# Value and gate units of six blocks of a state-space output projection: 512-column matmuls into pairs of banks, halves summed by two engines

## The chip, the cores and the metric

The kernel runs on one core of one Trainium2 chip. The metric is the device time of one execution in microseconds (us); less is better. TensorE (PE) multiplies, VectorE (DVE), ScalarE (ACT) and GpSimd (POOL) do the elementwise work, and SyncE (SP) issues nearly all of the DMA transfers.

## The reference, cut to what matters

The kernel is a two-layer trunk on 256 tokens of width 1024. Each layer is half a SwiGLU feed-forward (FFN), a mixer, and half an FFN again, each with a residual and an RMS norm ahead of it. Layer 0's mixer is a diagonal state-space model, layer 1's is stick-breaking attention. The change touches the end of the state-space mixer, after its output `y`:

```
z = jax.nn.gelu(y).astype(h.dtype)
val, gate = jnp.split(z @ w_out, 2, axis=-1)     # w_out: 1024 x 2048
return val * jax.nn.sigmoid(gate)
...
h = h + mixed
h = h + 0.5 * swiglu_ffn(rms_norm(h, ffn2_norm[layer]), ffn2_w_in[layer], ffn2_w_out[layer])
```

## The kernel before, in words

**Layout.** Everything is held transposed: 128 channels on the partitions, 256 tokens in the free dimension, so a width of 1024 is eight blocks (KB = 8). Weights come from one stream of 342 units of 128x1024 float32 (512 KB each). A unit of columns is the 1024x128 slice of a matrix that gives one block of 128 output channels, cut into eight 128x128 pieces.

**Precision.** A product of float32 values is made from three products of rounded halves: high weights by high activations, high by low, low by high. So each weight unit passes through ACT (`split_hi`, L364: high part) and DVE (`split_lo`, L803: the rest). Each unit has a slot in a ring of three raw buffers and in a ring of four split ones. `split_after(n)` splits unit n+4; its ACT part waits until PE has finished unit n, since it takes that unit's slot. SP loads the next raw unit into a slot when DVE has made the low part of the unit that was there (L313).

**Two ways to multiply a unit.** `output_unit` and `column_unit` go through `three` (L1294): for each of eight pieces, three matmuls of 256 columns (L1299, L1300, L1301), which all add into the same 256 columns of PSUM. `wide_unit` (L1311), used by most of the FFN units, makes eight matmuls of 512 columns (L1314): the high weights times high and low activations, which lie next to each other, into the two halves of a PSUM bank. Eight matmuls of 256 columns (L1317) then add low weights times high activations to the first half. The two halves of the bank have to be added afterwards, outside PE.

**The stage around the change.** The output projection has eight blocks `cb`, each with a value unit and a gate unit: units 2cb and 2cb+1 of the stage, called U0 to U15 here; the next FFN's first two units are U16 and U17, its next two U18 and U19. The activations are `m_hi` and `m_lo`. Blocks 0 and 1 are woven into the end of the state-space work by `value_gate` (L1681). Blocks 2 to 7 are a plain loop on PE (L1755), value in columns 0 to 255 and gate in columns 256 to 511 of bank `gu[cb % 2]`. Each engine has one program in order:

- ACT (L642): `norm_block(2, cb-1)`, that is the scaled block of the next norm (L496) and, for every second block, a square of two blocks (L510); then `split_after` for unit U(2cb); a wait for both units of the block; the sigmoid of the gate (L647); `split_after` for U(2cb+1).
- DVE (L1136): the low split for U(2cb); value times sigmoid (L1141); add to the residual `x` (L1144); the low split for U(2cb+1); `low_part(2, cb-1)` (L943), the low part of the next norm's block.
- POOL adds the squares (L1940), three additions in all.
- PE, after block 7, starts the next FFN at once (`ffn_first(1, ...)`, L1438): `two_units` (L1321) takes eight steps kb, each of six matmuls, and step kb waits for block kb's low part (`g_ready`). Then `squares` (L1411) waits for POOL's last addition, and then come the two units of `ffn_second`.

Of the kernel before, what the change touches and what calls it, by code (L numbers as in the profile page):

```python
# [31 lines left out]
ALU = mybir.AluOpType  # L32
ACT = mybir.ActivationFunctionType

P = 128
SEQ = 256
# [64 lines left out]
def trunk(nc, x_in, gains, last_gain, wstream, lam_re, lam_im, log_dt, b_re, b_im, c_re, c_im, skip, out):  # L101
    with ExitStack() as ctx:
        def sb(name, shape, dt=F32):
            return ctx.enter_context(nc.sbuf_tensor(name, shape, dt))

        def sem(name):
            return ctx.enter_context(nc.semaphore(name))
# [29 lines left out]

        with nc.sbuf_tensor("low_part", [P, 4096], F32) as low:
            pass
        m_hi = sb("m_hi", [P, KB, SEQ], F32R)  # L140
        m_lo = sb("m_lo", [P, KB, SEQ], F32R)
        with nc.sbuf_tensor("s5_memory", [P, 26 * 1024], F32) as arena:
            pass
        state_in = [low[:, :].rearrange("p (a s) -> p a s", a=PAIRS),
# [16 lines left out]

        state_im = arena[:, 24576:25600].rearrange("p (k a c) -> p k a c", k=2, a=QP)
        own_u = arena[:, 25600:26624].rearrange("p (k t n) -> p k t n", k=2, t=2)
        mod = tmp[:, :, :, :].rearrange("p a b t -> p (a b t)").rearrange("p (k n) -> p k n", k=4)


# [61 lines left out]
        m_hi_ready, m_ready = sem("m_hi_ready"), sem("m_ready")  # L228
        z_reduced, neg_ready = sem("z_reduced"), sem("neg_ready")
        sg_ready, mix_read = sem("sg_ready"), sem("mix_read")  # L230
        rcol_done, rcol_ready, v_ready = sem("rcol_done"), sem("rcol_ready"), sem("v_ready")
        att_const, qk_ready, logits_done = sem("att_const"), sem("qk_ready"), sem("logits_done")
        az_ready, ez_ready, ln_ready = sem("az_ready"), sem("ez_ready"), sem("ln_ready")
# [14 lines left out]
        def turned_z(q):  # L248

            return acc[:, q, :].rearrange("p (j t c) -> p t c j", j=STEPS, t=2)  # L250

        def kept_bank(d):

# [102 lines left out]
        def _(act):  # L356
# [233 lines left out]
            def s5_mixer():  # L590
                b = S5_BASE
                def inputs(q):
                    act.wait_ge(unit_done, b + 2 * q + 2)
                    if q == 0:
                        act.wait_ge(rot_ready, 1)
                    if q >= 2:
                        act.wait_ge(u_moved, q - 1)
                    act.activation(own_u[:, q % 2].rearrange("p t (j c) -> p t c j", j=STEPS),
                                   acc[:, q, :].rearrange("p (t c j) -> p t c j", t=2, j=STEPS),
                                   ACT.Copy).then_inc(u_copied, 1)  # L600

                inputs(0)
                root_by_steps(1)
                split_after(b)
                split_after(b + 1)
                split_after(b + 2)
                inputs(1)
                split_after(b + 3)
                split_after(b + 4)
                inputs(2)  # L610
                split_after(b + 5)
                split_after(b + 6)
                inputs(3)
                split_after(b + 7)

                def gelu(q):
                    act.wait_ge(y_done, q + 1)
                    act.activation(z_of(q), acc[:, q, :].rearrange("p (i j h) -> p j i h", i=4, j=STEPS),
                                   ACT.Gelu_apprx_tanh).then_inc(z_ready, 1)

                def round_z(q):
                    act.wait_ge(z_turned, q + 1)
                    act.activation(m_hi[:, 2 * q:2 * q + 2, :].rearrange("p t (c j) -> p t c j", j=STEPS),
                                   turned_z(q), ACT.Copy).then_inc(m_hi_ready, 2)

                def low_z(q):
                    act.wait_ge(z_reduced, q + 1)
                    act.activation(m_lo[:, 2 * q:2 * q + 2, :].rearrange("p t (c j) -> p t c j", j=STEPS),
                                   turned_z(q), ACT.Copy).then_inc(m_ready, 2)

                gelu(0)
                gelu(1)
                round_z(0)
                round_z(1)
                gelu(2)
                low_z(0)
                low_z(1)
                round_z(2)
                gelu(3)
                round_z(3)  # L640
                act.preload_act_table(ACT.Sigmoid)
                for cb in range(KB):  # L642
                    if cb:
                        norm_block(2, cb - 1)
                    split_after(b + KB + 2 * cb)
                    act.wait_ge(unit_done, b + KB + 2 * cb + 2)
                    act.activation(tmp[:, cb % 2, 2, :], gu[:, cb % 2, SEQ:2 * SEQ],  # L647
                                   ACT.Sigmoid).then_inc(sg_ready, 1)
                    split_after(b + KB + 2 * cb + 1)
                norm_block(2, KB - 1)  # L650

            def attention():
# [138 lines left out]
        def _(dve):  # L791
# [319 lines left out]
            def s5_mixer():  # L1111
                b = S5_BASE
                root_by_steps(1)
                s5_scale_u(0)
                split_after(b)
                split_after(b + 1)
                s5_scan(0)
                s5_scale_u(1)
                s5_state(0)
                split_after(b + 2)  # L1120
                split_after(b + 3)
                s5_scan(1)
                s5_scale_u(2)
                s5_state(1)
                split_after(b + 4)
                s5_scan(2)
                s5_scale_u(3)
                s5_state(2)
                s5_scan(3)
                s5_state(3)  # L1130
                split_after(b + 5)
                s5_low(2)
                split_after(b + 6)
                split_after(b + 7)
                s5_low(3)
                for cb in range(KB):  # L1136
                    split_after(b + KB + 2 * cb)
                    dve.wait_ge(sg_ready, cb + 1)
                    if cb >= 2:
                        dve.wait_ge(x_ready, KB + cb - 1)  # L1140
                    dve.tensor_tensor(tmp[:, cb % 2, 3, :], gu[:, cb % 2, 0:SEQ], tmp[:, cb % 2, 2, :],  # L1141
                                      ALU.mult).then_inc(mix_read, 1)
                    dve.wait_ge(mix_read, cb + 1)
                    dve.tensor_tensor(x[:, cb, :], x[:, cb, :], tmp[:, cb % 2, 3, :], ALU.add).then_inc(x_ready, 1)  # L1144
                    split_after(b + KB + 2 * cb + 1)
                    if cb:
                        low_part(2, cb - 1)
                low_part(2, KB - 1)
# [144 lines left out]
        def _(pe):  # L1293
# [14 lines left out]
                if kbs[-1] == KB - 1:  # L1308
                    last.then_inc(unit_done, 1)

            def wide_unit(bank, s):  # L1311

                for kb in range(KB):
                    pe.matmul(bank.rearrange("p (r t) -> p r t", r=2), w_hi[:, s, P * kb:P * kb + P],  # L1314
                              g_both[:, :, kb, :], start=kb == 0, stop=False, skip_group_check=True)
                for kb in range(KB):
                    last = pe.matmul(bank[:, 0:SEQ], w_lo[:, s, P * kb:P * kb + P], g_hi[:, kb, :], start=False,  # L1317
                                     stop=kb == KB - 1, skip_group_check=True)
                last.then_inc(unit_done, 1)

# [117 lines left out]
            def ffn_first(n, norm_index):  # L1438
# [1 line left out]
                if n:  # L1440
                    pe.wait_ge(gu_scaled, NF * n)
                if n == 1:
                    pe.wait_ge(mix_read, KB - 1)
                if n == 3:
                    pe.wait_ge(x_ready, 5 * KB - 1)
                if n:
# [19 lines left out]
            def ffn_second(n):  # L1466

                g = gate_unit(FFN_BASE[n], 1)
                if n:
                    pe.wait_ge(gu_scaled, NF * n)  # L1470
                if n == 1:
                    pe.wait_ge(mix_read, KB)
                if n == 3:
                    pe.wait_ge(x_ready, 5 * KB)
                pe.wait_ge(lo_ready, g + 1)
                column_unit(first_bank(n, 1)[:, 0:SEQ], g % RING)
                pe.wait_ge(lo_ready, g + 2)
                column_unit(first_bank(n, 1)[:, SEQ:2 * SEQ], (g + 1) % RING)
                if n in KEPT:
                    return  # L1480
                pe.wait_ge(lo_ready, g + 3)
                pe.wait_ge(hlo_ready, NF * n + 1)
                if n == 3:
                    pe.wait_ge(x_copied, 2)
                    pe.wait_ge(x_copied_dve, 2)
                down_unit(n, (g + 2) % RING, 0, first=True)
# [213 lines left out]
            def s5_mixer():  # L1700
# [53 lines left out]
                value_gate(1, late, PASSES, last=True)  # L1754
                for cb in range(2, KB):  # L1755
                    n = b + KB + 2 * cb
                    pe.wait_ge(mix_read, cb - 1)
                    for r in range(2):
                        pe.wait_ge(lo_ready, n + r + 1)
                        output_unit(gu[:, cb % 2, SEQ * r:SEQ * (r + 1)], (n + r) % RING)  # L1760

            def output_unit(dst, s):

# [437 lines left out]
```

## Time and profile before

| what | value |
|---|---|
| median of three timed executions | 1003.06 us |
| the three | 1001.39, 1003.06, 1003.19 us |
| profiled execution, span from first to last instruction | 999.6 us |
| median less the span (what lies around it) | 3.46 us |
| PE busy, share of the span | 987.1 us, 99% |
| DVE busy | 744.5 us, 74% |
| ACT busy | 571.2 us, 57% |
| POOL busy | 114.4 us, 11% |

The profile is of one execution, which has no time of its own but the span; launch and end lie around it. Times in rows count from the span's start. A matmul's duration includes its passage through the array, and matmuls overlap, so the rate of PE is read from one start to the next. The same goes for ACT and DVE, whose next instruction may start up to 0.1 us before the end that is shown for the one ahead of it. The stage of the change lies between 267 and 323 us.

### The profile page before, as it was taken

The page shows a single profiled execution, that of the slowest core. Times are in us where ns is not written, and L with a number is a line of the kernel's source. Part 1 is how long each engine was busy: PE and PEld are TensorE (multiplying, and loading weights), DVE is VectorE, ACT ScalarE, POOL GpSimd, SP SyncE. Part 2 cuts the span into 40 slices and gives each one's busy share as a digit, 9 for nine tenths or more (in the row PEclk, how much of TensorE's full clock was granted, in tenths as well). Part 3 has the DMA queues.
Part 4 walks back from the last instruction along what each step waited for, and adds up shares of the span by engine and source line. Part 5 has one row for each costly group of instructions (what it writes and reads, how often), then busy time and mean ns, then how long its engine had stood idle before and what let it go on. Part 6 is the DMA issues. An engine that isn't in the chain of part 4 may idle for free.

```text
span 999.6 us, 19015 instructions
## 1 busy us (share of the span) xinstructions
PE 987.1 (99%) x7304; PEld 904.0 (90%) x7304; DVE 744.5 (74%) x922; ACT 571.2 (57%) x794; POOL 114.4 (11%) x144
## 2 busy tenths in 40 slices
PE   8999999999999999999999999999999999999997
PEld 8999999989999888888898888888899898888886
DVE  5789986889976777777687777776566587666666
ACT  7444447573365655555465555555599765555555
POOL 4854138100001000000010000001000010000000
PEclk9999999999999999999999999999999999999999
DMA  7555555443075565666646666566544256655563
GB/s 253 192 174 183 170 177 164 149 132 121 23 218 184 183 196 185 190 183 191 196 148 214 189 188 190 184 180 193 186 126 125 85 154 218 190 192 188 190 190 108
DMA packets 49049, 172.57 MB, mean 173 GB/s; under 512 B 6097, under 2 KB 6097, under 8 KB 48977
## 3 DMA queue, kind: packets, MB, share of 16 engines
q1 hardware_dynamic: 48544, 170.99, 54.3%
q8 instruction: 54, 0.88, 0.4%
q10 hardware_dynamic: 432, 0.55, 0.2%
q14 instruction: 19, 0.15, 0.0%
HBM read 170.47 MB, written 1.05 MB: 172 GB/s over the span
## 4 chain that ended last, share of the span: by engine, by line
PE 73%; DVE 13%; POOL 6%; ACT 4%; issue 4%; DMA 1%; SPq 0%; DVEq 0%; POOLq 0%; ACTq 0%
PE mx L1314 11%; PE gu L1314 11%; PE mx L1317 6%; PE gu L1317 6%; PE acc L1356 4%; PE gu L1299 4%; PE gu L1300 4%; PE gu L1301 4%; DVE w_lo L803 4%; PE acc L1360 2%; PE gu L1356 2%; PE mx L1356 2%; PE acc L1343 2%; PE acc L1345 2%; PE acc L1347 2%
## 5 line engine op out<-in xcount | busy, mean ns | idle before, releaser
L803 DVE TENSOR_TENSOR w_lo<-raw,w_hi 128x1024 fp32r<-128x1024 f32 x258 | 324.3, 1266 | 91.0 <-ACT w_hi L364 90.4
L364 ACT ACTIVATE w_hi<-raw 128x1024 fp32r<-128x1024 f32 x259 | 270.5, 1052 | 80.8 <-DMA raw<-wstream_dram 22.3
L1299 PE MATMUL gu<-g,w_hi 128*128 128x256 f32 x560 | 161.4, 288 | 1.5 <-DVE g L943 1.3
L1300 PE MATMUL gu<-g,w_hi 128*128 128x256 f32 x560 | 158.4, 283 | 0.0
L1301 PE MATMUL gu<-g,w_lo 128*128 128x256 f32 x560 | 158.4, 283 | 0.0
L1314 PE MATMUL mx<-g,w_hi 128*128 128x512 f32 x480 | 119.9, 392 | 0.0
L1314 PE MATMUL gu<-g,w_hi 128*128 128x512 f32 x464 | 116.2, 392 | 0.0
L1299 PEld LDWEIGHTS gu<-g,w_hi 128*128 128x128 f32 x560 | 107.3, 192 | 2.3 <-issue 1.5
L1300 PEld LDWEIGHTS gu<-g,w_hi 128*128 128x128 f32 x560 | 107.4, 192 | 0.1
L1301 PEld LDWEIGHTS gu<-g,w_lo 128*128 128x128 f32 x560 | 107.3, 192 | 0.0
L1314 PEld LDWEIGHTS mx<-g,w_hi 128*128 128x128 f32 x480 | 87.0, 189 | 16.0
L1314 PEld LDWEIGHTS gu<-g,w_hi 128*128 128x128 f32 x464 | 83.8, 188 | 15.6
L374 ACT ACTIVATE tmp<-tmp 128x256 f32<-128x256 f32 x68 | 28.4, 418 | 108.8 <-DVE tmp L813 86.6
L1940 POOL TENSOR_TENSOR ssq<-ssq,tmp 128x512 f32<-128x512 f32 x12 | 18.5, 1538 | 583.6 <-ACT tmp L510 583.6
L877 DVE TENSOR_TENSOR w_lo<-raw,w_hi 128x1024 fp32r<-128x1024 f32 x58 | 70.8, 1223 | 16.2 <-ACT w_hi L479 16.2
L1317 PEld LDWEIGHTS mx<-g,w_lo 128*128 128x128 f32 x480 | 65.5, 190 | 4.7
L1317 PEld LDWEIGHTS gu<-g,w_lo 128*128 128x128 f32 x464 | 63.2, 190 | 4.7
L1317 PE MATMUL mx<-g,w_lo 128*128 128x256 f32 x480 | 66.9, 282 | 0.0
L479 ACT ACTIVATE w_hi<-raw 128x1024 fp32r<-128x1024 f32 x57 | 60.0, 1053 | 11.1 <-PE mx L1317 5.1
L1317 PE MATMUL gu<-g,w_lo 128*128 128x256 f32 x464 | 64.6, 282 | 0.0
L820 DVE TENSOR_TENSOR tmp<-tmp 128x256 f32<-128x256 f32 x88 | 40.5, 460 | 12.3 <-ACT tmp L374 11.6
L1299 PE MATMUL acc<-h_hi,w_hi 128*128 128x256 f32 x168 | 48.4, 288 | 0.1
(309 smaller groups left out, 1927.1 us busy)
## 6 DMA issues: line engine op xcount, KB each, us to landing
raw<-wstream_dram SPq DMA_DIRECT2D x318, 512.0 KB, 3.7
x<-x_in_dram SPq DMA_DIRECT2D x4, 256.0 KB, 5.9
raw<-wstream_dram SPq DMA_DIRECT2D x3, 256.0 KB, 5.7
out_dram<-x_tok SPq DMA_DIRECT2D x3, 256.0 KB, 2.0
gain_row<-last_gain_dram SPq DMA_DIRECT2D x1, 512.0 KB, 4.4
raw<-wstream_dram ACTq DMA_DIRECT2D x1, 256.0 KB, 4.6
s_memory<-b_re_dram SPq DMA_DIRECT2D x1, 256.0 KB, 4.6
s_memory<-b_im_dram SPq DMA_DIRECT2D x1, 256.0 KB, 5.2
```

The costliest lines, as they stand in the source:

```text
L364: act.activation(weights(unit)[0], raw[:, s_raw, :], ACT.Copy).then_inc(hi_ready, 1)
L374: act.activation(tmp[:, f % 2, 2, :], tmp[:, f % 2, 0, :], ACT.Silu).then_inc(silu_ready, 1)
L479: act.activation(w_hi[:, n0 % RING, :], raw[:, n0 % RAW, :], ACT.Copy).then_inc(hi_ready, 1)
L803: dve.tensor_tensor(lo, raw[:, n % RAW, :], hi.bitcast(F32), ALU.subtract).then_inc(lo_ready, 1)
L820: dve.tensor_tensor(tmp[:, m, 3, :], tmp[:, m, 2, :], tmp[:, m, 1, :], ALU.mult).then_inc(h_ready, 1)
L877: dve.tensor_tensor(w_lo[:, n0 % RING, :], raw[:, n0 % RAW, :], w_hi[:, n0 % RING, :].bitcast(F32), ALU.subtract).then_inc(lo_ready, 1)
L1299: pe.matmul(dst, a, hi, start=start, stop=False, skip_group_check=check)
L1300: pe.matmul(dst, a, lo, start=False, stop=False, skip_group_check=check)
L1301: return pe.matmul(dst, b_, hi, start=False, stop=stop, skip_group_check=check)
L1314: pe.matmul(bank.rearrange("p (r t) -> p r t", r=2), w_hi[:, s, P * kb:P * kb + P], g_both[:, :, kb, :], start=kb == 0, stop=False, skip_g ...
L1317: last = pe.matmul(bank[:, 0:SEQ], w_lo[:, s, P * kb:P * kb + P], g_hi[:, kb, :], start=False, stop=kb == KB - 1, skip_group_check=True)
L1356: pe.matmul(kept_bank(d).rearrange("p (i t) -> p i t", i=2), w_hi[:, s, at:at + P], h_kept[:, 2 * p + r, :, :], start=p == 0 and r == 0, s ...
```

## The change

Blocks 2 to 7 use `wide_unit` for both units. Each unit now takes a whole bank, so a block takes a pair of banks, and `mix_banks` deals out pairs of the eight: `mx`, the first half of `acc`, its second half, `gu`, `mx`, the first half of `acc`. `m_hi` and `m_lo` become two parts of one tensor, so that a matmul can read both. The halves are summed in two steps: ACT copies the upper halves of both banks to SBUF (`mixed`, in memory that the stage no longer uses), and DVE adds the lower halves to the copy. Sigmoid and product then read `mixed` and not PSUM. In ACT's program the second `split_after` of a block moves between the copy and the sigmoid; in DVE's it moves from behind the addition to `x` to between the sum and the product. PE's wait for the block before the last (`mix_read`) is replaced by waits for the pair's former readers, and the next FFN waits for block 6's sum. Blocks 0 and 1 are as before.

```diff
-        m_hi = sb("m_hi", [P, KB, SEQ], F32R)
-        m_lo = sb("m_lo", [P, KB, SEQ], F32R)
+        m_both = sb("m", [P, 2, KB, SEQ], F32R)
+        m_hi, m_lo = m_both[:, 0], m_both[:, 1]
...
+        mixed = arena[:, 25600:26624].rearrange("p (k r t) -> p k r t", k=2, r=2)
...
+        def mix_banks(cb):
+
+            return mx if cb in (2, 6) else gu if cb == 5 else acc[:, 2:4, :] if cb == 4 else acc[:, 0:2, :]
...
                     split_after(b + KB + 2 * cb)
                     act.wait_ge(unit_done, b + KB + 2 * cb + 2)
-                    act.activation(tmp[:, cb % 2, 2, :], gu[:, cb % 2, SEQ:2 * SEQ],
-                                   ACT.Sigmoid).then_inc(sg_ready, 1)
-                    split_after(b + KB + 2 * cb + 1)
+                    if cb >= 2:
+                        if cb >= 4:
+                            act.wait_ge(mix_read, cb - 1)
+                        act.activation(mixed[:, cb % 2], mix_banks(cb)[:, :, SEQ:2 * SEQ],
+                                       ACT.Copy).then_inc(mix_copied, 1)
+                        split_after(b + KB + 2 * cb + 1)
+                        act.wait_ge(mix_summed, cb - 1)
+                        gate = mixed[:, cb % 2, 1, :]
+                    else:
+                        gate = gu[:, cb, SEQ:2 * SEQ]
+                    act.activation(tmp[:, cb % 2, 2, :], gate, ACT.Sigmoid).then_inc(sg_ready, 1)
+                    if cb < 2:
+                        split_after(b + KB + 2 * cb + 1)
...
                     split_after(b + KB + 2 * cb)
+                    value = gu[:, cb % 2, 0:SEQ]
+                    if cb >= 2:
+                        dve.wait_ge(mix_copied, cb - 1)
+                        dve.tensor_tensor(mixed[:, cb % 2], mix_banks(cb)[:, :, 0:SEQ], mixed[:, cb % 2],
+                                          ALU.add).then_inc(mix_summed, 1)
+                        value = mixed[:, cb % 2, 0, :]
+                        split_after(b + KB + 2 * cb + 1)
+                        dve.wait_ge(mix_summed, cb - 1)
                     dve.wait_ge(sg_ready, cb + 1)
                     if cb >= 2:
                         dve.wait_ge(x_ready, KB + cb - 1)
-                    dve.tensor_tensor(tmp[:, cb % 2, 3, :], gu[:, cb % 2, 0:SEQ], tmp[:, cb % 2, 2, :],
+                    dve.tensor_tensor(tmp[:, cb % 2, 3, :], value, tmp[:, cb % 2, 2, :],
                                       ALU.mult).then_inc(mix_read, 1)
                     dve.wait_ge(mix_read, cb + 1)
                     dve.tensor_tensor(x[:, cb, :], x[:, cb, :], tmp[:, cb % 2, 3, :], ALU.add).then_inc(x_ready, 1)
-                    split_after(b + KB + 2 * cb + 1)
+                    if cb < 2:
+                        split_after(b + KB + 2 * cb + 1)
                     if cb:
                         low_part(2, cb - 1)
...
-            def wide_unit(bank, s):
+            def wide_unit(bank, s, both=g_both):
...
                 if n == 1:
-                    pe.wait_ge(mix_read, KB - 1)
+                    pe.wait_ge(mix_summed, KB - 3)
...
-                if n == 1:
-                    pe.wait_ge(mix_read, KB)
...
                 for cb in range(2, KB):
                     n = b + KB + 2 * cb
-                    pe.wait_ge(mix_read, cb - 1)
+                    if cb == 2:
+                        pe.wait_ge(inflow_read, 4)
+                        pe.wait_ge(sum_ready, 2)
+                        pe.wait_ge(root_ready, 2)
+                    elif cb == 5:
+                        pe.wait_ge(mix_read, 2)
+                    elif cb >= 6:
+                        pe.wait_ge(mix_summed, cb - 5 if cb == 6 else 2)
                     for r in range(2):
                         pe.wait_ge(lo_ready, n + r + 1)
-                        output_unit(gu[:, cb % 2, SEQ * r:SEQ * (r + 1)], (n + r) % RING)
+                        wide_unit(mix_banks(cb)[:, r, :], (n + r) % RING, m_both)
```

## Rows read from the trace of the kernel before

**Rows 1.** The page: busy time and share of the span.
```profile
PE 987.1 (99%) x7304; PEld 904.0 (90%) x7304; DVE 744.5 (74%) x922; ACT 571.2 (57%) x794; POOL 114.4 (11%) x144
```

**Rows 2.** Busy time by stretch: PE, PEld, DVE, ACT, POOL, granted clock, DMA share, GB/s.
```profile
200.00:220.00 20.00, 18.65 (x155) 18.30 (x154) 17.26 (x26) 13.98 (x24) 0.13 (x1) 1.00 0.48 156
282.00:325.00 43.00, 43.00 (x359) 42.80 (x358) 31.75 (x41) 25.32 (x37) 5.98 (x10) 1.00 0.65 196
```

**Rows 3.** Timeline of PE, output stage to squares: start, duration, what.
```profile
282.51 0.39 PE L1299 MATMUL gu<-m_hi,w_hi 128*128 128x256 f32 x1
...
316.79 0.28 PE L1299 MATMUL gu<-g,w_hi 128*128 128x256 f32 x1
...
321.10 0.35 PE L1299 MATMUL gu<-g,w_hi 128*128 128x256 f32 x1
...
322.60 0.59 PE L1413 MATMUL mx<-ssq,ones 128*128 128x256 f32 x2
```

**Rows 4.** Timeline of PE, wide units and first use of hidden blocks.
```profile
329.21 2.00 PE L1314 MATMUL mx<-g,w_hi 128*128 128x512 f32 x8
331.05 1.11 PE L1317 MATMUL mx<-g,w_lo 128*128 128x256 f32 x8
332.00 2.00 PE L1314 MATMUL mx<-g,w_hi 128*128 128x512 f32 x8
...
334.79 2.02 PE L1356 MATMUL acc<-h_kept,w_hi 128*128 128x512 f32 x8
```

**Rows 5.** Timeline of ACT; idle time before an instruction and its releaser in brackets.
```profile
288.58 1.06 ACT L364 ACTIVATE w_hi<-raw 128x1024 fp32r<-128x1024 f32 x1 [0.88 <-DMA raw<-wstream_dram]
...
296.62 0.62 ACT L510 ACTIVATE tmp<-x 128x512 f32<-128x512 f32 x1
297.17 1.06 ACT L364 ACTIVATE w_hi<-raw 128x1024 fp32r<-128x1024 f32 x1
...
318.32 0.51 ACT L496 ACTIVATE g<-x,gain 128x256 fp32r<-128x256 f32 x1
318.74 0.62 ACT L510 ACTIVATE tmp<-x 128x512 f32<-128x512 f32 x1
```

**Rows 6.** Timeline of DVE.
```profile
289.68 1.22 DVE L803 TENSOR_TENSOR w_lo<-raw,w_hi 128x1024 fp32r<-128x1024 f32 x1 [1.23 <-ACT w_hi L364]
290.82 0.42 DVE L1141 TENSOR_TENSOR tmp<-gu,tmp 128x256 f32<-128x256 f32 x1
291.27 0.42 DVE L1144 TENSOR_TENSOR x<-x,tmp 128x256 f32<-128x256 f32 x1
291.61 1.22 DVE L803 TENSOR_TENSOR w_lo<-raw,w_hi 128x1024 fp32r<-128x1024 f32 x1
292.75 0.48 DVE L943 SCALAR_TENSOR_TENSOR g<-x,gain,g 128x256 fp32r<-128x256 f32 x1
```

**Rows 7.** What ACT waited for, 282 to 325: us in total, times, longest.
```profile
ACT w_hi L364 <- DMA raw<-wstream_dram: 3.2, 5, 1.1
```

**Rows 8.** Timeline of ACT: a copy of the same shape in the FFN.
```profile
348.97 0.60 ACT L428 ACTIVATE tmp<-mx 128x512 f32<-128x512 f32 x1 [0.25 <-PE mx L1317]
349.47 1.05 ACT L364 ACTIVATE w_hi<-raw 128x1024 fp32r<-128x1024 f32 x1
```

**Rows 9.** Timeline of DVE: a sum of the same shape in the FFN.
```profile
337.20 0.68 DVE L856 TENSOR_TENSOR tmp<-mx,tmp 128x512 f32<-128x512 f32 x1
337.92 0.69 DVE L859 TENSOR_TENSOR tmp<-tmp,rstd 128x512 f32<-128x512 f32 x1
338.53 1.22 DVE L803 TENSOR_TENSOR w_lo<-raw,w_hi 128x1024 fp32r<-128x1024 f32 x1
```

**Rows 10.** Timeline of POOL about 60 us: two copies.
```profile
60.06 3.93 POOL L2039 COPY s_memory<-s_memory 64x2048 f32<-64x2048 f32 x2 [11.72 <-DVE s_memory L985]
```

**Rows 11.** Timeline of DVE beside those copies.
```profile
61.08 1.15 DVE L820 TENSOR_TENSOR tmp<-tmp 128x256 f32<-128x256 f32 x1 [0.55 <-ACT tmp L374]
62.15 2.91 DVE L803 TENSOR_TENSOR w_lo<-raw,w_hi 128x1024 fp32r<-128x1024 f32 x1
```

**Rows 12.** Timeline of POOL, last addition of squares, and the longest instruction behind it.
```profile
319.43 1.30 POOL L1940 TENSOR_TENSOR ssq<-ssq,tmp 128x512 f32<-128x512 f32 x1 [10.10 <-ACT tmp L510]
...
321.62 0.40 POOL L2069 CAST neg_r<-neg 128x256 fp32r<-128x256 f32 x1
```

**Rows 13.** Timeline of DVE behind the last block: low parts, reciprocal, last hidden block.
```profile
319.49 1.91 DVE L943 SCALAR_TENSOR_TENSOR g<-x,gain,g 128x256 fp32r<-128x256 f32 x2
324.17 1.75 DVE L937 RECIPROCAL rstd<-rstd 128x256 f32<-128x256 f32 x1 [2.77 <-ACT rstd L388]
...
334.04 0.43 DVE L827 TENSOR_TENSOR h_kept<-tmp,h_kept 128x256 fp32r<-128x256 f32 x1 [0.55 <-ACT h_kept L378]
```

More of the change, by code:

```diff
@@ L230, in trunk @@
         sg_ready, mix_read = sem("sg_ready"), sem("mix_read")
+        mix_copied, mix_summed = sem("mix_copied"), sem("mix_summed")
         rcol_done, rcol_ready, v_ready = sem("rcol_done"), sem("rcol_ready"), sem("v_ready")
@@ L1309, in column_unit @@
                     last.then_inc(unit_done, 1)
-            def wide_unit(bank, s):
+            def wide_unit(bank, s, both=g_both):
                 for kb in range(KB):
                     pe.matmul(bank.rearrange("p (r t) -> p r t", r=2), w_hi[:, s, P * kb:P * kb + P],
-                              g_both[:, :, kb, :], start=kb == 0, stop=False, skip_group_check=True)
+                              both[:, :, kb, :], start=kb == 0, stop=False, skip_group_check=True)
                 for kb in range(KB):
-                    last = pe.matmul(bank[:, 0:SEQ], w_lo[:, s, P * kb:P * kb + P], g_hi[:, kb, :], start=False,
+                    last = pe.matmul(bank[:, 0:SEQ], w_lo[:, s, P * kb:P * kb + P], both[:, 0, kb, :], start=False,
                                      stop=kb == KB - 1, skip_group_check=True)
```

## The prediction, made before the changed kernel was run

> **What bounds the kernel now.** I read the page first. PE is busy 99% of the span, every other engine much less [rows 1]; PE's end sets the time, and anything else counts only where it makes PE wait. Next, busy time by stretch for the stage of the change: PE is busy all of 282 to 325 us at the full granted clock (1.00, the 2.4 GHz level), DVE 31.75 of 43 us and ACT 25.32 [rows 2]. Here too PE is the bound, and the others have about a quarter of their time to spare. Then the timelines of each engine in that stage, which give the rate of PE, the order of the ACT and DVE work, and above all how closely the next FFN follows. Step kb=6 of its first two units starts at 321.10 where its six-matmul rhythm allows it just about then (316.79 plus six steps of 0.72 is 321.11), and DVE's two last low parts start only at 319.49 and take 1.91 us together, because POOL adds squares at the same time [rows 3, 12, 13]. So block 7's results are used with almost no slack. That handover is what I follow, since a share of busy time doesn't show it.
>
> **What the change takes from PE.** The twelve units of blocks 2 to 7 run from 282.51 to 316.79, 34.28 us, or 2.857 us each [rows 3]. A wide unit takes 2.79 us: 329.21 to 332.00, and again to 334.79 [rows 4]. Twelve of them are 33.48, so PE saves 0.80 us and would be ready for the next FFN at 315.99. The whole gain is at most 0.8 us in 1003. The matmuls replaced are 24 of 256 columns by 8 of 512 and 8 of 256; the columns streamed are the same, 6144 per unit.
>
> By the rows, a 512-column matmul costs 0.230 us (1.84 us for eight) and a 256-column one 0.119 [rows 3, 4], so merging two of them saves 0.008. The Trainium skill, page TensorE: Matmul & The Clock Gate, section Back-to-back issue gap, gives a start-to-start time of columns divided by 2.4 GHz plus 2.5 ns. By that formula, an estimate, a unit would go only from 2.62 to 2.60 us and twelve units would save 0.24 us in place of 0.80. It speaks against the change; the measured starts are slower than it in both forms, and no run here yet shows which difference holds for these units.
>
> **What it adds to ACT and DVE.** Per block ACT gets a copy of 128x512 from PSUM (0.60 us, the next starting 0.50 after) and DVE a sum of the same shape (0.68; 0.61 to the next where it doesn't depend, as after L859) [rows 8, 9]. Product and sigmoid keep their shapes. As work this is covered: DVE gets 6 x 0.61 = 3.7 us where it had 11 us idle [rows 2]. PE's new waits are for readings done long before. Weights stay ahead of PE as well, as the steps below show.
>
> **The loop.** What isn't covered is the order. ACT begins block cb+1 with `norm_block(cb)`, which waits for DVE's addition to x; only then does it split the next unit, for which DVE waits. The second low split used to stand behind the addition to x and now stands in front of it. So each block is one serial loop. From the start E of ACT's first split of a block, start to start: split on ACT 1.10 (288.58 to 289.68), low split 1.14, sum 0.61, second low split 1.14, product 0.45, addition to x until ACT's scaling 0.46 (0.42, and 0.04 of handover as in 288.58+1.06 to 289.68), scaling 0.42, and with a square, for blocks 3, 5 and 7, another 0.55 [rows 5, 6, 9]. That is 5.32 us, or 5.87 with a square. ACT's copy and sigmoid run beside DVE's two splits and are hidden by them. Before, with no sum and no second split in the loop, the same sum gives 1.10+1.14+0.45+0.46+0.42 = 3.57 us (4.12 with a square).
>
> POOL adds to it. In the rows DVE instructions with both inputs in SBUF are held by a POOL copy: L820 takes 1.15 us beside it, and L803 2.91, ending 1.07 us after the copies' end at 63.99 [rows 10, 11]. In the new order POOL's addition starts 0.69 us after the start of the square and takes 1.30 [rows 5, 12], so it ends 1.99 after it; the next low split starts 1.65 after it and would end at 2.88, but by that row ends at 3.06. That is 0.17 more after blocks 3 and 5.
>
> A pair of blocks costs the loop 5.32+5.87+0.17 = 11.36 us and PE 4 x 2.79 = 11.16. The loop is as slow as PE, and it starts late: block 2's split starts at 288.58 because the raw unit lands then, and ACT waited 3.2 us for such landings in this stretch [rows 5, 7]. From there nothing gives it slack: E3 = 288.58+5.32 = 293.90, E4 = 299.77, E5 = 305.26, E6 = 311.13, E7 = 316.62. At each of them the units of its block come done in time (block 7's at 315.99+0.16), so the loop is set by itself and not by PE. The low parts of U16 and U17, for which the next FFN waits, end at E6+1.10+0.17+1.22 = 313.6 and at about 315.4, ahead of 315.99.
>
> **The tail.** From E7: 1.10+1.14+0.61+1.14+0.45+0.46 = 4.90 to the scaling of block 7, at 321.52. DVE's low part of block 6 starts 0.34 after the addition to x (291.27 to 291.61 [rows 6]), at 321.40, and ends at 321.88 at 0.48 for one [rows 6]. PE wants it at 315.99 + 6 x 0.72 = 320.31, and stands for 1.6 us. It does steps 6 and 7 from 321.92 to 323.36. The square starts at 321.94, POOL's addition at 322.63, ends at 323.93, and PE's `squares` starts at about 323.97, after another 0.6 us of standing. Before, it started at 322.60 [rows 3]. The difference is +1.37 us: PE's 0.80 is swallowed whole, since the chain of ACT, DVE and POOL now sets the start of `squares`, whatever PE does.
>
> Behind it the distance should be as before. The chain from `squares` through root, reciprocal (324.17) and hidden blocks ends at 334.47, and PE uses it at 334.79 [rows 4, 13], a slack of 0.3 us. POOL's mask preparation, which lay ahead of the reciprocal, now falls beside it. Whether a reciprocal is held by POOL no row shows; if not, nothing changes, and if so, by at most the longest such instruction, 0.40 us [rows 12], of which 0.3 is slack. I take 0, upper end 0.1. PE standing for 2 us needn't lower its clock: in 200 to 220 us it was idle for 1.35 us at a granted clock of 1.00 [rows 2].
>
> **Sum.** Span 999.6 + 1.4 = 1001.0. The median of the three runs is 3.46 us over the span of the profiled one; with the same around it, 1004.5 us.
>
> **Rivals.** The bound of what a measurement of this kernel can tell from no change is 0.2%, 2.0 us.
> *A, the forecast:* the loop sets the tail, +1.4. Its 40-odd steps may each be off by 0.02 or so, and not all to one side: +0.7 to +2.2, 1003.8 to 1005.3. Chance 0.55.
> *B, the loop keeps up with PE:* raw units land some 0.5 us earlier or ACT and DVE overlap more than the starts show. At best block 7's copy starts at 315.99+0.2, so E7 is 315.2, and `squares` starts at 315.2+7.35 = 322.6: about 0, 1003.1. For it: the two periods differ by only 0.1 us per block. Against it: E2 is already late. Chance 0.18.
> *C, the gain arrives:* -0.8, 1002.3. It needs block 7's tail hidden, and even rival B's best case doesn't hide it. Chance 0.05.
> *D, slower on the other side of the bound:* late landings. A raw unit is loaded only when DVE has made the low part three units before; with rings of three, a landing that is late stays late. Each such delay pushes E2 to E7 one for one, since no loop has slack. The waits seen are up to 1.1 us [rows 7]; from 0.6 us in sum on, the change is slower by over 2.0. With 1.1 more: +2.5, 1005.6. Chance 0.18. The remaining 0.04 is for what I haven't seen.
>
> A page rule makes one more way. The Trainium skill, page SBUF — State Buffer, section Who interferes with whom, says that a VectorE instruction with two SBUF inputs contends with a GpSimd one that reads SBUF. The changed product is now of that kind, and would be held if it met POOL's addition; by the starts above the products come at E+3.99, before the square, and never meet it.
>
> **How the numbers follow.** The predicted time is A's. A's own range is 1003.8 to 1005.3; the range for 8 in 10 reaches over B and most of D, and takes in that three runs of one kernel differ by 1.8 us: 1002.3 to 1006.3. Slower by over 0.2%: D and A's upper edge, 0.18+0.07 = 0.25. Faster by over 0.2% has no mechanism (the whole gain is 0.8 us), 0.03 for scatter. Within 0.2%: 0.72.
>
> **What would show it.** PE: wide units of 2.79 us without gaps from 282.5 to 316.0. ACT's first splits of blocks 3 to 7 about 5.3 and 5.9 us apart in turn, released by DVE's addition to x by way of the scaling. PE waiting for the low part of block 6 by 1 to 2 us, then for the squares; `squares` at 324. The prediction is wrong if ACT stands waiting for PE in blocks 5 to 7 (B), if its splits wait for DMA there (D), if wide units take other than 2.79 us, or if the distance from `squares` to 334.79 grows beyond 12.2 us.

## The result, and the profile after

| | before | changed |
|---|---|---|
| median, 13 runs each | 1001.73 us | 1003.79 us |
| lowest to highest | 1001.09 to 1003.72 | 1002.99 to 1005.41 |
| span of the profiled execution | 999.6 us | 1002.8 us |

The ratio is 1.0018 with a 95% interval of 1.0011 to 1.0025: the changed kernel is slower by some 1.8 us, 1.1 to 2.5 (the two medians differ by 2.06). With 13 runs the median of before is 1.3 us lower than that of the three it was forecast from, so the forecast level of 1004.5 us lies 0.7 above the measured one; the shift is the fairer test: 1.4 forecast, 1.8 measured.

The two profiled spans differ by 3.2 us, more than the runs do. To see what belongs to the change, four distances on PE are read instead of the span. "Block 2" is the first matmul of block 2's value unit, "next FFN" the first matmul that reads `g`, "squares" the first that reads `ssq`, "hidden block" the first that reads `h_kept`.

| distance, us | before | forecast | changed |
|---|---|---|---|
| start of the span to block 2 | 282.51 | same | 283.30 |
| block 2 to next FFN (12 units) | 34.28 | 33.48 | 33.72 |
| block 2 to squares | 40.09 | 41.46 | 41.50 |
| squares to hidden block | 12.19 | 12.19 to 12.29 | 12.30 |
| hidden block to the end of the span | 664.81 | same | 665.70 |

The stage itself loses 1.41 us and the stretch behind it 0.11, 1.52 in all. The other 0.79 and 0.89 us lie before and behind, in code that the change doesn't touch; "What moved the spans" below returns to them.

The timeline of PE in the changed kernel, from block 2 to the first hidden block:

```profile
283.30 2.03 PE L1339 MATMUL mx<-m,w_hi 128*128 128x512 f32 x8
285.17 1.12 PE L1342 MATMUL mx<-m,w_lo 128*128 128x256 f32 x8
286.12 2.02 PE L1339 MATMUL mx<-m,w_hi 128*128 128x512 f32 x8
...
317.02 0.28 PE L1324 MATMUL gu<-g,w_hi 128*128 128x256 f32 x1
...
322.77 0.39 PE L1324 MATMUL gu<-g,w_hi 128*128 128x256 f32 x1 [1.29 <-DVE g L959]
...
324.80 0.70 PE L1438 MATMUL mx<-ssq,ones 128*128 128x256 f32 x2 [0.33 <-POOL ssq L1970]
325.33 0.59 PE L1439 MATMUL mx<-ssq,ones 128*128 128x256 f32 x2
...
331.51 2.00 PE L1339 MATMUL mx<-g,w_hi 128*128 128x512 f32 x8
...
337.10 2.02 PE L1381 MATMUL acc<-h_kept,w_hi 128*128 128x512 f32 x8
```

Beside [rows 3, 4] the reader is to see three things. PE gets to the next FFN 0.56 us earlier in the stage than before. Then it stands twice where it stood nowhere: before the first matmul of step kb=6, waiting for DVE's low part of block 6, and before the squares, waiting for POOL. And the squares, 324.80 - 283.30 = 41.50 us after block 2, are later than before although PE had less to do.

The timeline of ACT in the changed kernel: the first split of each block (L370), the copy (L656) and the scaling (L502) that waits for DVE:

```profile
289.34 1.06 ACT L370 ACTIVATE w_hi<-raw 128x1024 fp32r<-128x1024 f32 x1 [0.63 <-DMA raw<-wstream_dram]
290.30 0.58 ACT L656 ACTIVATE s_memory<-mx 128x512 f32<-128x512 f32 x1
291.26 1.06 ACT L370 ACTIVATE w_hi<-raw 128x1024 fp32r<-128x1024 f32 x1 [0.37 <-DMA raw<-wstream_dram]
...
299.69 0.51 ACT L502 ACTIVATE g<-x,gain 128x256 fp32r<-128x256 f32 x1 [1.51 <-DVE x L1168]
300.10 0.61 ACT L516 ACTIVATE tmp<-x 128x512 f32<-128x512 f32 x1
300.62 1.04 ACT L370 ACTIVATE w_hi<-raw 128x1024 fp32r<-128x1024 f32 x1
...
317.07 0.51 ACT L502 ACTIVATE g<-x,gain 128x256 fp32r<-128x256 f32 x1 [1.51 <-DVE x L1168]
317.49 1.04 ACT L370 ACTIVATE w_hi<-raw 128x1024 fp32r<-128x1024 f32 x1
```

In [rows 5] and their neighbours ACT's splits were ended by DMA or PE; now ACT stands 1.51 us in every block from 4 on, and 1.69 in block 3, until DVE's addition to x (L1168), and the next split follows it without another wait. The first splits start at 289.34, 294.82, 300.62, 306.16, 311.96 and 317.49: 5.48, 5.80, 5.54, 5.80 and 5.53 us apart, where 5.32, 5.87, 5.49, 5.87 and 5.49 were forecast. The first is longer because the second split of block 2, of unit U9, waited for its raw unit until 291.26. This is the serial loop.

DVE in blocks 4 and 7 of the changed kernel, with POOL's addition of squares that holds the low split:

```profile
301.70 1.48 DVE L819 TENSOR_TENSOR w_lo<-raw,w_hi 128x1024 fp32r<-128x1024 f32 x1 [1.65 <-ACT w_hi L370]
303.10 0.68 DVE L1157 TENSOR_TENSOR s_memory<-acc,s_memory 128x512 f32<-128x512 f32 x1
303.70 1.21 DVE L819 TENSOR_TENSOR w_lo<-raw,w_hi 128x1024 fp32r<-128x1024 f32 x1
...
318.57 1.23 DVE L819 TENSOR_TENSOR w_lo<-raw,w_hi 128x1024 fp32r<-128x1024 f32 x1 [1.13 <-ACT w_hi L370]
319.71 0.69 DVE L1157 TENSOR_TENSOR s_memory<-acc,s_memory 128x512 f32<-128x512 f32 x1
...
321.90 0.42 DVE L1168 TENSOR_TENSOR x<-x,tmp 128x256 f32<-128x256 f32 x1
322.24 0.48 DVE L959 SCALAR_TENSOR_TENSOR g<-x,gain,g 128x256 fp32r<-128x256 f32 x1
322.90 0.48 DVE L959 SCALAR_TENSOR_TENSOR g<-x,gain,g 128x256 fp32r<-128x256 f32 x1 [0.18 <-ACT g L502]
...
326.48 1.75 DVE L953 RECIPROCAL rstd<-rstd 128x256 f32<-128x256 f32 x1 [3.09 <-ACT rstd L394]
```
```profile
300.80 1.30 POOL L1970 TENSOR_TENSOR ssq<-ssq,tmp 128x512 f32<-128x512 f32 x1 [92.64 <-ACT tmp L516]
...
323.46 1.28 POOL L1970 TENSOR_TENSOR ssq<-ssq,tmp 128x512 f32<-128x512 f32 x1 [10.03 <-ACT tmp L516]
...
326.49 0.29 POOL L2102 CAST ident_b<-ident 128x128 bf16<-128x128 f32 x1
326.85 0.30 POOL L2103 CAST big_b<-big 128x128 bf16<-128x128 f32 x1
```

The split that meets POOL takes 1.48 us where another takes 1.23. The product, x, scaling, square and POOL's last addition then run one after the other until 324.74, and PE's squares start at 324.80.

### The profile page after: what moved, and what is told of

The parts are those of the page before. It is cut to its first block, busy times and chain, and to the rows that moved or that the text cites. A ratio compares the mean times of both kernels' runs of the same rounds, so it can differ in the third digit from the quotient of the medians.

```text
span 1002.8 us, 18838 instructions
## 1 busy us (share of the span) xinstructions
PE 988.0 (99%) x7208; PEld 900.0 (90%) x7208; DVE 746.5 (74%) x928; ACT 574.3 (57%) x800; POOL 113.7 (11%) x144
## 4 chain that ended last, share of the span: by engine, by line
PE 79%; DVE 10%; POOL 3%; ACT 3%; issue 2%; DMA 1%; SPq 0%; DVEq 0%; POOLq 0%; ACTq 0%
PE mx L1339 11%; PE gu L1339 11%; PE mx L1342 6%; PE gu L1342 6%; PE gu L1324 5%; PE gu L1325 5%; PE gu L1326 5%; PE acc L1381 4%; DVE w_lo L819 3%; PE gu L1381 2%; PE mx L1381 2%; PE acc L1385 2%; PE acc L1368 2%; PE acc L1370 2%; PE acc L1372 2%
## 5 line engine op out<-in xcount | busy, mean ns | idle before, releaser
L370 ACT ACTIVATE w_hi<-raw 128x1024 fp32r<-128x1024 f32 x259 | 271.1, 1052 | 77.2 <-DMA raw<-wstream_dram 26.4
L836 DVE TENSOR_TENSOR tmp<-tmp 128x256 f32<-128x256 f32 x88 | 40.6, 461 | 12.2 <-ACT tmp L380 11.6
```

The costliest lines, as they stand in the source:

```text
L370: act.activation(weights(unit)[0], raw[:, s_raw, :], ACT.Copy).then_inc(hi_ready, 1)
L836: dve.tensor_tensor(tmp[:, m, 3, :], tmp[:, m, 2, :], tmp[:, m, 1, :], ALU.mult).then_inc(h_ready, 1)
```

## The experiments

Eight kernels ran, each in five rounds against the kernel before: eleven executions of each of the first seven, five of the last. The table gives the same distances as above, read from each one's trace; the ratios are to the kernel before, with 95% intervals.

| kernel | block 2 to next FFN | block 2 to squares | squares to hidden block | ratio |
|---|---|---|---|---|
| before | 34.28 | 40.09 | 12.19 | 1 |
| changed | 33.72 | 41.50 | 12.30 | 1.0018 (1.0011 to 1.0025) |
| first split moved on ACT | 33.72 | 40.00 | 12.30 | 1.0004 (0.9995 to 1.0013) |
| reordered | 33.72 | 40.05 | 12.31 | 0.9998 (0.9989 to 1.0007) |
| reordered, last split behind squares | 33.72 | 39.46 | 12.19 | 0.9995 (0.9986 to 1.0004) |
| no copy, no sum | 33.71 | 39.53 | 12.19 | 0.9998 (0.9989 to 1.0007) |
| before, second low split moved | 34.28 | 40.35 | 12.30 | 1.0003 (0.9994 to 1.0012) |
| wide blocks 5 to 7 only | 34.04 | 40.40 | 12.30 | 1.0004 (0.9995 to 1.0013) |
| wide block 7 only | 34.15 | 40.43 | 12.30 | 1.0011 (1.0002 to 1.0020) |
| sum made twice | 36.06 | 44.95 | 12.29 | 1.0064 (1.0051 to 1.0078) |

**Does the loop go away when its first link does?** One move on ACT, in the changed kernel:

```diff
                 for cb in range(KB):
+                    if cb >= 3:
+                        split_after(b + KB + 2 * cb)
                     if cb:
                         norm_block(2, cb - 1)
-                    split_after(b + KB + 2 * cb)
+                    if cb < 3:
+                        split_after(b + KB + 2 * cb)
```

> The changed kernel with one move on ACT alone: for blocks 3 to 7 the first split of a block is issued ahead of the scaling of the block before. Theory 1 (the serial loop of ACT and DVE sets the tail): ACT's split of 1.10 us leaves the loop, a block costs DVE about 4.5 us against PE's 5.6, the loop waits for PE again, and from the start of block 2 on PE to the squares it takes 33.7 + 6.3 = 40.0 us (41.5 in the changed kernel, 40.1 in the kernel before): -0.1 us against before, ratio 0.9999. PE waits about 0.5 us for POOL's squares and at most 0.2 us for block 6's low part. Rival (the loss has nothing to do with the order: copies, sums and 512-column matmuls slow something else): the distance stays at 41.5 and the ratio at 1.0018.

The distance is 40.00 us, as expected, with every copy, sum and wide matmul still there. In its timeline of ACT the first splits of the late blocks are again ended by PE, and so is the copy:

```profile
315.11 1.06 ACT L370 ACTIVATE w_hi<-raw 128x1024 fp32r<-128x1024 f32 x1 [1.01 <-PE acc L1345]
316.08 0.49 ACT L502 ACTIVATE g<-x,gain 128x256 fp32r<-128x256 f32 x1
317.87 0.60 ACT L659 ACTIVATE s_memory<-acc 128x512 f32<-128x512 f32 x1 [1.30 <-PE acc L1345]
```

So 1.50 of the changed kernel's 41.50 us hang on where that one split stands. Of the two waits on PE only the one for POOL is left (0.34 us in its row). The timed ratio, 1.0004, agrees in direction: its interval reaches no higher than 1.0013, which still overlaps the changed kernel's from 1.0011 on. It is the trace that shows the difference.

**What is the PE side worth alone?** The changed kernel with its bank pairs and wide units, but with ACT's copy and DVE's sum left out; sigmoid and product read the lower halves from PSUM, so the high-by-low products of blocks 2 to 7 don't enter the output. The second splits of ACT and DVE are back where the kernel before has them, and PE waits for products in place of sums:

```diff
-                        act.activation(mixed[:, cb % 2], mix_banks(cb)[:, :, SEQ:2 * SEQ],
-                                       ACT.Copy).then_inc(mix_copied, 1)
-                        split_after(b + KB + 2 * cb + 1)
-                        act.wait_ge(mix_summed, cb - 1)
...
+                    gate = mix_banks(cb)[:, 1, 0:SEQ] if cb >= 2 else gu[:, cb, SEQ:2 * SEQ]
                     act.activation(tmp[:, cb % 2, 2, :], gate, ACT.Sigmoid).then_inc(sg_ready, 1)
+                    split_after(b + KB + 2 * cb + 1)
...
-                        dve.tensor_tensor(mixed[:, cb % 2], mix_banks(cb)[:, :, 0:SEQ], mixed[:, cb % 2],
-                                          ALU.add).then_inc(mix_summed, 1)
...
+                    value = mix_banks(cb)[:, 0, 0:SEQ] if cb >= 2 else gu[:, cb, 0:SEQ]
```

> The change on PE alone: wide units and bank pairs as in the changed kernel, but ACT's copy and DVE's sum are left out and sigmoid and product read the lower halves from PSUM in the old order, so the high-by-low products of blocks 2 to 7 are computed and not added to the output. It measures what the 512-column matmuls alone are worth. Theory 1: from block 2 to the squares 33.7 + 5.8 = 39.5 us, 0.6 less than before, PE waits nowhere, ratio 0.9994. Rival (what the formula of columns by 2.4 GHz says): 0.24 us saved, 39.85. Rival (the PE side itself is what slows the kernel): 41 us or more, ratio 1.001 or more.

The units take 33.71 us, the squares come at 39.53, 0.56 us less than before, and PE waits nowhere in between. That is the whole gain to be had, 0.56 us or 0.06%. The rival of 39.85 us, a saving of 0.24, is out; the timed ratio, 0.9998 (0.9989 to 1.0007), can't show so little.

**Does the gain survive with the copies and sums in place?** The first split stays where the first experiment put it. In addition ACT makes the sigmoid before its second split; DVE makes product and addition straight after the sum, and block 7's second low split last:

```diff
                        ACT.Copy).then_inc(mix_copied, 1)
-                        split_after(b + KB + 2 * cb + 1)
                         act.wait_ge(mix_summed, cb - 1)
...
                     act.activation(tmp[:, cb % 2, 2, :], gate, ACT.Sigmoid).then_inc(sg_ready, 1)
-                    if cb < 2:
-                        split_after(b + KB + 2 * cb + 1)
+                    split_after(b + KB + 2 * cb + 1)
...
-                    if cb < 2:
+                    if cb < KB - 1:
                         split_after(b + KB + 2 * cb + 1)
                     if cb:
                         low_part(2, cb - 1)
                 low_part(2, KB - 1)
+                split_after(b + KB + 2 * KB - 1)
```

> As the run with the first split moved, and the second split off the chain too: ACT makes the sigmoid before the second split, DVE makes product and addition to x straight after the sum, and block 7's second low split after the last low parts. Theory 1: the squares are ready at 5.3 us after PE's last output matmul's successor starts, PE wants them at 5.8, so PE waits nowhere; from block 2 to the squares 33.7 + 5.8 = 39.5 us, all that PE saves (0.56 us by the trace of the changed kernel) shows: ratio 0.9994. Rival (sums and copies cost PE something by themselves): 40 us or more and a ratio of 1.000 to 1.002.

This one missed: 40.05 and not 39.5. PE no longer waits for low parts, but still for POOL. DVE and POOL in its trace:

```profile
319.85 0.48 DVE L960 SCALAR_TENSOR_TENSOR g<-x,gain,g 128x256 fp32r<-128x256 f32 x1 [0.18 <-ACT g L502]
320.25 1.22 DVE L820 TENSOR_TENSOR w_lo<-raw,w_hi 128x1024 fp32r<-128x1024 f32 x1
```
```profile
320.42 2.19 POOL L1971 TENSOR_TENSOR ssq<-ssq,tmp 128x512 f32<-128x512 f32 x1 [8.47 <-ACT tmp L516]
```

The low split that I had put last started 0.17 us ahead of POOL's addition, and the addition took 2.19 us in place of 1.30. In [rows 10, 11] POOL held DVE; here DVE holds POOL. So the next run lets that split wait for POOL:

```diff
                 low_part(2, KB - 1)
+                dve.wait_ge(sq_added, 9)
                 split_after(b + KB + 2 * KB - 1)
```

> As the reordered run, with one wait more on DVE: block 7's second low split starts only when POOL's last addition of squares is done. In the reordered run that split began 0.17 us ahead of POOL's addition, which then took 2.19 us and not 1.30. Theory 1 (two instructions that read SBUF on DVE and POOL shut each other out, and the chain sets the squares): POOL's addition takes 1.30 us again, the squares are ready 5.4 us after the next FFN's first matmul, PE wants them at 5.8 and waits nowhere: 39.5 us from block 2 to the squares, 12.2 from there to the first hidden block, ratio 0.9994. Rival (POOL was slow for another reason, or the copies and sums cost PE something): 40.05 as before, ratio 0.9998 or more.

```profile
320.30 1.30 POOL L1972 TENSOR_TENSOR ssq<-ssq,tmp 128x512 f32<-128x512 f32 x1 [8.45 <-ACT tmp L516]
```

The addition takes 1.30 us again, the squares come at 39.46, and the stretch behind is back at 12.19. All of PE's saving arrives, with the sums made. The median, 1001.14 us, is 0.7 below that of the kernel before in the same rounds, but the interval of 0.9986 to 1.0004 includes no change: it is the best order found, not one that is shown to be faster.

**Does DVE's order alone cost anything?** The kernel before, narrow units and no sum, ACT's order untouched, with DVE's second low split moved as the change moves it:

```diff
                     split_after(b + KB + 2 * cb)
+                    if cb >= 2:
+                        split_after(b + KB + 2 * cb + 1)
                     dve.wait_ge(sg_ready, cb + 1)
...
-                    split_after(b + KB + 2 * cb + 1)
+                    if cb < 2:
+                        split_after(b + KB + 2 * cb + 1)
```

> The kernel before with one move: in blocks 2 to 7 DVE makes the second low split ahead of the product, as in the changed kernel; narrow units, no copy, no sum. Theory 1: the loop is 4.7 and 5.3 us against PE's 5.71 and keeps up; only the tail is later: POOL's squares come 6.06 us after the next FFN's first matmul in place of 5.8, so from block 2 to the squares 40.35 us and a ratio of 1.0003. Rival (the move alone makes the loss): 41.5 us, ratio 1.0018.

40.35 us, to the hundredth. The loop keeps up with PE as long as it has no sum in it; only block 7's tail shows the move.

**Share per block, or a late start?** The changed kernel's order with fewer wide blocks; the others use `output_unit` and `gu` as before. This is the cut with blocks 5 to 7 wide; in the other kernel 7 stands in place of 5, and the banks and waits follow in both:

```diff
-                    if cb >= 2:
+                    if cb >= 5:
...
+                        if cb < 5:
+                            output_unit(gu[:, cb % 2, SEQ * r:SEQ * (r + 1)], (n + r) % RING)
+                        else:
+                            wide_unit(mix_banks(cb)[:, r, :], (n + r) % RING, m_both)
```

> The changed kernel's order, but only blocks 5, 6 and 7 are wide (in the second half of acc, mx, the first half of acc); blocks 2 to 4 are as before. Theory 1: the loop starts from a block that is on time, not from block 2, whose first split waits for its raw unit (3 us behind the earliest moment that PE allows); at a loop of 5.3 and 5.9 us against PE's 5.6 it falls behind by little, and the squares come 6.5 us after the next FFN's first matmul: 34.0 + 6.5 = 40.5 us from block 2 on, +0.4 against before, ratio 1.0004. Rival (every wide block adds its share, 1.41/6 us): +0.7 us, 40.8.

> Only block 7 is wide, with the changed kernel's order; blocks 2 to 6 are as before. Theory 1: no loop builds up, only the tail of one block is longer: its squares come 6.3 us after the next FFN's first matmul, 34.2 + 6.3 = 40.5 us from block 2 on, +0.4, the same as with three wide blocks; ratio 1.0004. Rival (a share for each wide block): +0.2 us, 40.3.

40.40 and 40.43 us: three wide blocks cost the squares no more than one, +0.3 against before, and six cost +1.4. So the loss isn't a share per block. A block that starts on time only has the longer tail (0.3 us). Starting with block 2, whose first split waits for its raw unit until 6.0 us after PE has begun the block (283.30 to 289.34), the loop carries that lateness to the end, since at 5.63 us a block (28.15 us for five) against PE's 5.62 it can't catch up. In block 7 the first split still starts 6.09 us behind PE's start of the block (311.40 to 317.49). With blocks 5 to 7 wide it starts 4.67 us behind:

```profile
311.42 2.02 PE L1339 MATMUL acc<-m,w_hi 128*128 128x512 f32 x8
...
316.09 1.04 ACT L370 ACTIVATE w_hi<-raw 128x1024 fp32r<-128x1024 f32 x1
```

The difference, 1.42 us, is that of the squares behind the next FFN's first matmul: 7.78 (41.50 - 33.72) against 6.36 (40.40 - 34.04). No run has all six blocks wide and block 2 on time, so that the late start is what does it rests on these readings.

With only block 7 wide the timed ratio, 1.0011, is above the 1.0004 forecast, which its interval (1.0002 to 1.0020) still holds. What is more lies outside the span: the spans of its eleven executions have the same median as with blocks 5 to 7 wide, 1000.5 us, but the executions last 1.95 to 3.16 us longer than their spans, and those of the kernel before in the same rounds 1.68 to 1.87. The cause is open.

**Is DVE's sum hidden work?** The changed kernel, with one instruction more per block, which writes into memory that nobody reads:

```diff
                         dve.wait_ge(mix_copied, cb - 1)
+                        dve.tensor_tensor(spare, mix_banks(cb)[:, :, 0:SEQ], mixed[:, cb % 2], ALU.add)
                         dve.tensor_tensor(mixed[:, cb % 2], mix_banks(cb)[:, :, 0:SEQ], mixed[:, cb % 2],
```

> The changed kernel with DVE's sum made twice in each of blocks 2 to 7 (the first time into memory that nobody reads). Theory 1: each block's loop is 0.61 us longer, 5.9 and 6.5 us, and all of it arrives: +3.7 us from block 2 to the squares, 45.2, ratio 1.0055; PE also waits for the low parts of the next FFN's first units. Rival (DVE has a quarter of its time idle in the stage, so a sum is hidden): 41.5 us, ratio 1.0018.

The squares come at 44.95, 3.45 us later than in the changed kernel, for six sums of 0.61 (3.66). What is missing lies in the first period, which grows by 0.41 only: the wait for U9's raw unit is covered now. The timed ratio, 1.0064, is above the 1.0055 forecast, which its interval (1.0051 to 1.0078) holds. That is 6.4 us where stage and the stretch behind it show 4.96 against the kernel before; the other 1.4 is not explained. The stage is one in which DVE of the changed kernel is busy 32 of 43 us, and yet a further sum is paid nearly in full. PE's waits in its trace:

```profile
318.67 0.36 PE L1326 MATMUL gu<-g,w_hi 128*128 128x256 f32 x1 [2.18 <-DVE w_lo L820]
...
325.53 0.39 PE L1326 MATMUL gu<-g,w_hi 128*128 128x256 f32 x1 [2.31 <-DVE g L960]
...
327.56 0.70 PE L1440 MATMUL mx<-ssq,ones 128*128 128x256 f32 x2 [0.33 <-POOL ssq L1972]
```

**What moved the spans.** The stretches ahead of block 2 and behind the first hidden block vary from one profiled execution to another. Block 2 starts between 282.49 and 283.95 us in the ten traces, and the rest takes 664.70 to 664.81 us in six of them and 665.70 to 666.15 in four: the changed kernel, first split moved, no copy and no sum, last split behind squares. All four have one wait of PE, of 0.73 to 1.17 us, that none of the six has, here in the changed kernel:

```profile
534.02 1.06 ACT L370 ACTIVATE w_hi<-raw 128x1024 fp32r<-128x1024 f32 x1 [1.90 <-DMA raw<-wstream_dram]
537.80 2.10 PE L1381 MATMUL acc<-h_kept,w_hi 128*128 128x512 f32 x8 [0.73 <-DVE h_kept L843]
```

It is a handover of hidden blocks like that at 334.79, one FFN further on; in the kernel before the block is ready 0.70 us ahead of its use there. What precedes it in all four is a weight unit that lands late: ACT stands 1.90 us for it in this trace and 2.34, 2.33 and 2.00 in the other three, and at most 0.61 for any unit between 524 and 545 us in the six. It comes with and without the loss in the stage, so the comparison of two spans would have doubled the effect. Why the unit lands late in some executions was not tried.

## Why the prediction held, step by step

- **What bounds.** Right. PE's waits behind the stage, not any engine's share, carry the loss.
- **PE's saving.** The direction was right, the term mis-sized: 0.80 us forecast from FFN units of 2.79, 0.56 measured. The same unit takes 2.81 us here (33.72 / 12), alternately 2.82 and 2.80. Part of the miss was in sight before: 2.79 was read from two units, and five units of that FFN in a row take 13.98 us (334.79 to 348.77), 2.796 each. The term didn't enter the forecast, since the chain sets the squares whatever PE does. The measured value lies between the two prices of the prediction. The formula in the Trainium skill, page TensorE: Matmul & The Clock Gate, section Back-to-back issue gap, by which our estimate was 0.24 us, is given there for the isolated gap; these streams with a weight load for every matmul don't bear it out (a 256-column matmul takes 0.119 us from start to start [rows 3], by the formula 0.109).
- **Added work is covered as work, not as order.** Right: reordering alone brings all of it under cover (39.46), and doubling the sum costs nearly its full length (3.45 of 3.66).
- **The loop.** Its five periods sum to 28.15 us; 28.04 forecast. The links ACT stands for are the ones named. The hold by POOL was under-sized, 1.40 us from the start of the held split to the next against 1.14 (0.26, not the 0.17 of the forecast, whose own figures, 3.06 less 2.88, give 0.18). Against that, blocks with a square were 0.07 shorter, and the held ones 0.04 to 0.05 in the rest.
- **The late start.** Right, and it carries more of the loss than the forecast's text gave it: 1.1 of the 1.4 us is there with six wide blocks from block 2 on and not with three from block 5 on, by the readings given with those two kernels.
- **The tail.** Squares at 41.46 forecast, 41.50 measured. PE stood for 1.43 us before step 6 (322.77 against 317.02 + 6 x 0.72 = 321.34) where 1.6 was forecast, and 0.5 before the squares where 0.6 was. Both are shorter because PE came 0.24 us later than forecast. That the squares came within 0.04 us is luck in part: the larger hold (0.18 in two blocks) and the late landing (0.16) were offset by the shorter blocks (0.23), and the start and the tail by another 0.07.
- **Behind the squares.** 0 forecast with 0.1 as upper end; 0.11 measured. It isn't the reciprocal, which takes 1.75 us as before, though two POOL casts run beside it. In the seven traces where PE had to wait for POOL at the squares this distance is 12.29 to 12.31, in the three where it didn't 12.19.
- **The rivals.** The loop doesn't keep up (B): ACT waits for DVE and not for PE in blocks 3 to 7. The gain doesn't arrive (C). Late landings (D) took 0.16 us of the first period and no more.
- **Its own signs of being wrong.** Two of the four came: wide units take 2.81 us and not 2.79, and the distance behind the squares is 12.30 and not at most 12.2. They cost 0.24 us of the saving and 0.11 us behind the stage; neither is a link of the chain that sets the squares.
- **The level.** That 1004.5 came within 0.7 us is luck. The 3.46 us around the span are the median of three executions less the span of one of them. Each of the thirteen executions of the changed kernel lasts 1.69 to 1.87 us longer than its own span; with 1.8 the forecast span of 1001.0 gives 1002.8, 1.0 below the median measured. And 1003.79 lies as near to rival B's 1003.1 as to 1004.5: the shift and the traces decide between them, not the level.
- **The total.** Shown by the traces are 1.52 us; timed are 1.8 with an interval from 1.1 on. Whether the 0.3 between them is anything can't be told.

## What to carry to other kernels

Before work is added to an engine with idle time, write down the order of each engine's program around it and add up the loop from one block to the same point of the next, waits between engines included; the loop has to stay shorter than the block on the bounding engine, with enough to spare to make up a late start. Here a further sum of 0.6 us in an engine idle for a quarter of the time cost nearly what it took, and in the changed kernel moving one independent instruction ahead of a wait took the stage's loss away (40.00 us against 40.09 before). A gain of 0.06% on the bounding engine is gone with the first such wait at a handover: look at what is needed first behind the stage, and keep everything else off that tail, also an instruction of another engine that would hold it.

## What the hardware showed that was not expected

- The same eight 512-column and eight 256-column matmuls take 2.80 to 2.82 us a unit with these activations and 2.79 to 2.81 in the FFN; the eight wide ones take 1.85 to 1.87 us from their first start to the next matmul's where the FFN's take 1.83 to 1.86. The cause was not looked for.
- The hold between DVE and POOL works both ways, and in both cases read here it is the later of the two that is held: POOL's addition took 2.19 us behind a DVE split begun 0.17 us earlier, DVE's split 1.48 in place of 1.23 behind a POOL addition. A reciprocal with one SBUF input wasn't held by POOL's casts (1.75 us with and without).
- A wait of PE for POOL at the squares, be it 0.15 or 0.42 us long, goes with another 0.1 us behind it: the first two matmuls of the squares take 0.70 us and not 0.59 in every trace with the wait.
